# Dividing the attention weights by their sums on ScalarE instead of VectorE in a two-layer hybrid encoder

## The edit

VectorE still adds the sink's term to the sums and inverts them, and now raises a new semaphore, `s_rd`, at that point. The multiplication of the weights by the inverted sums is four `ACT.Copy` activations on ScalarE, one for each head, with the inverted sum as the scale of each row. For a group inside the layer's sequence they stand on ScalarE behind the exponentials of the next group. For the first and the last group of a layer they stand ahead of ScalarE's copy of the transposed weights. TensorE's wait for the divided weights is the same semaphore, `s_tn`, raised by ScalarE.

```diff
@@ semaphores
+        s_rd = sem("attention_sums_inverted")
@@ ScalarE, attention(l)
+                grp = {x[0]: x for x in groups(l)}
+
+                def normalise(n):
+
+                    _, s, q, nk, _ = grp[n]
+                    act.wait_ge(s_rd, n + 1)
+                    pr = prob_of(s, q, nk)
+                    for c in range(AH // 2):
+                        ins = nc.scalar.activation(pr[:, c, :], pr[:, c, :], ACT.Copy,
+                                                   scale=small_of(s, q, 4)[:, c:c + 1])
+                    ins.then_inc(s_tn, 1)
+
@@ ScalarE, exps
                     es = small_of(s, q, 3)
                     nc.scalar.activation(es, es, ACT.Exp).then_inc(s_ted, 1)
+                    if n > A0[l] + 1:
+                        normalise(n - 1)
                     yield
@@ ScalarE, outputs
                     q0, nq = TILES[s]
+                    if n in (A0[l], A0[l + 1] - 1):
+                        normalise(n)
                     act.wait_ge(s_tp, n + 1)
@@ VectorE, outputs
                     rs, es, rd = (small_of(s, q, i) for i in (2, 3, 4))
-                    pr = prob_of(s, q, nk)
                     dve.wait_ge(s_ted, n + 1)
                     link(v.tensor_tensor(rs, rs, es, ALU.add))
-                    link(v.reciprocal(rd, rs))
-                    v.tensor_tensor(pr, pr, bc(rd, 2, nk), ALU.mult).then_inc(s_tn, 1)
+                    v.reciprocal(rd, rs).then_inc(s_rd, 1)
                     yield
```

## The computation

```python
def _sink_attend(q, k, v, dist, valid, slopes, sink):
    s = jnp.einsum('bcqgrd,bckgd->bcgrqk', q, k).astype(jnp.float32) * (HEAD_DIM ** -0.5)
    s = s - slopes[None, :, :, None, None] * dist[:, None, None]
    s = jnp.where(valid[None, :, None, None, None, :], s, -jnp.inf)
    sk = sink.astype(jnp.float32)[None, None, :, :, None, None]
    m = jnp.maximum(jnp.max(s, axis=-1, keepdims=True), sk)
    p = jnp.exp(s - m)
    p = p / (jnp.sum(p, axis=-1, keepdims=True) + jnp.exp(sk - m))
    return jnp.einsum('bcgrqk,bckgd->bcqgrd', p.astype(v.dtype), v)
```

## Baseline

| | |
|---|---|
| median of three runs | 1878.76 us |
| time of the profiled execution | 1870.65 us |
| its span | 1868.9 us |
| mean granted TensorE clock | 0.971 |
| PE / VectorE / ScalarE / GpSimd busy | 96% / 77% / 45% / 48% |
| granted clock, 110 to 130 us, 130 to 150 us, 150 to 170 us | 0.69, 0.82, 0.84 |
| VectorE busy in those three (of 20 us each) | 15.40, 10.84, 16.97 us |
| ScalarE busy in those three | 5.79, 5.61, 5.07 us |
| PE busy in those three | 16.36, 17.69, 17.23 us |

### Its profile

One profiled execution on the slowest core, in us unless ns is written; L12 is line 12 of the kernel. 1 busy time (PEld: TensorE's weight loads), 2 busy tenths in 40 slices (PEclk: granted clock), 3 DMA queues, 4 the chain that ended last, 5 costly groups with the idle time before them and its releaser, 6 DMA issues.

```text
span 1868.9 us, 39083 instructions
## 1 busy us (share of the span) xinstructions
PE 1786.6 (96%) x14380; PEld 1739.1 (93%) x14380; DVE 1440.9 (77%) x3026; ACT 838.6 (45%) x1772; POOL 902.4 (48%) x635
## 2 busy tenths in 40 slices
PE   9978899999999799999999788999999999999999
PEld 8966899999999799999989767999999999999998
DVE  2686558794499889999956655688653998999997
ACT  6533442112466555455546234512114776555553
POOL 4895460033255757666537974602251333464540
PEclk9978899999999999999999788999999999999999
DMA  5400345699899979999944002458998997999995
GB/s 195 137 2 2 101 159 190 215 408 353 332 383 371 354 297 412 411 418 418 413 152 161 14 2 91 159 194 295 363 398 317 343 343 278 376 394 379 403 396 198
DMA packets 138649, 505.85 MB, mean 271 GB/s; under 512 B 15392, under 2 KB 15520, under 8 KB 138272
## 3 DMA queue, kind: packets, MB, share of 16 engines
q1 hardware_dynamic: 87840, 319.68, 46.2%
q0 software_dynamic: 50688, 184.57, 25.6%
HBM read 503.14 MB, written 1.05 MB: 270 GB/s over the span
## 4 chain that ended last, share of the span: by engine, by line
PE 73%; DVE 17%; DMA 4%; issue 3%; ACT 2%; POOL 1%; SPq 0%; ACTq 0%; DVEq 0%; POOLq 0%
PE ps L1096 72%; DMA w<-v_c 3%; DVE arena L2146 2%; DVE rows_w L1929 2%; DVE onehots_i L2078 2%; DVE w_lo L2130 1%; DVE rows_x L1929 1%; DVE arena L2099 1%; POOL rows_w L715 1%; DVE x_hi L2122 1%; DVE x_lo L1642 1%; DVE x L1649 1%; DVE arena L1694 1%; ACT w_hi L785 1%; DVE arena L1664 0%
## 5 line engine op out<-in xcount | busy, mean ns | idle before, releaser
L1096 PE MATMUL ps<-x_hi,w_hi 128*128 128x352 f32 (+2 forms) x2544 | 721.6, 343 | 19.7 <-DVE x_lo L1642 11.1
L1096 PE MATMUL ps<-x_hi,w_lo 128*128 128x176 f32 (+2 forms) x2544 | 648.3, 255 | 0.0
L1096 PE MATMUL ps<-x,w 128*128 128x176 f32 x4096 | 628.2, 313 | 0.0
L1096 PEld LDWEIGHTS ps<-x,w 128*128 128x128 f32 x4096 | 613.1, 191 | 0.3 <-issue 0.2
L1096 PEld LDWEIGHTS ps<-x_hi,w_hi 128*128 128x128 f32 x2544 | 480.8, 189 | 32.2 <-DVE x_hi L2122 7.7
L1096 PEld LDWEIGHTS ps<-x_hi,w_lo 128*128 128x128 f32 x2544 | 487.2, 192 | 0.0
L785 ACT CAST w_hi<-w 128x1024 fp32r<-128x1024 f32 x318 | 334.2, 1051 | 316.7 <-DMA w<-v_c 230.1
L715 POOL DMA_INDIRECT arena<-v_c,sel x176 | 317.4, 1803 | 220.1 <-DVE arena L2146 191.1
L683 POOL TENSOR_TENSOR w_lo<-w,w_hi 128x1024 fp32r<-128x1024 f32 x90 | 221.9, 2478 | 212.1 <-ACT w_hi L785 212.1
L2130 DVE TENSOR_TENSOR w_lo<-w,w_hi 128x1024 fp32r<-128x1024 f32 x228 | 278.9, 1223 | 28.8 <-ACT w_hi L785 28.4
L715 POOL DMA_INDIRECT rows_w<-ur_c,sel x116 | 138.1, 1191 | 184.2 <-DVE sel L1929 172.4
(11 more groups left out here) (194 smaller groups left out, 1776.4 us busy)
## 6 DMA issues: line engine op xcount, KB each, us to landing
w<-u_c SPq DMA_DIRECT2D x256, 512.0 KB, 6.1
w<-v_c SPq DMA_DIRECT2D x256, 512.0 KB, 6.5
w<-w_c SPq DMA_DIRECT2D x84, 512.0 KB, 3.5
arena<-v_c,sel POOLq DMA_INDIRECT x176, 8.2
arena<-keys_c SPq DMA_DIRECT2D x2, 1024.0 KB, 8.4
arena<-mix_c SPq DMA_DIRECT2D x2, 964.0 KB, 8.4
rows_w<-ur_c,sel POOLq DMA_INDIRECT x116, 7.8
h<-h SPq DMA_DIRECT2D x2, 544.0 KB, 4.6
```

Of the source, the lines that this page charges most:

```text
L1096: return nc.tensor.matmul(out_, lhsT, rhs, start=start, stop=stop, skip_group_check=True)
```

## On the chip

The kernel now needs 1.0% more time.

The changed kernel took 1896.18 us (median of 7 runs, 1886.93 to 1897.74) against 1879.02 us before (median of 7, 1869.7 to 1887.09): a ratio of 1.0101, 95% interval 1.0079 to 1.0124, or about 17 to 19 us slower. The prediction had 1891 us, range 1879 to 1900 us, and slower as the likeliest outcome.

What follows compares the result with a forecast made beforehand. No engine alone was the bound; TensorE, VectorE and ScalarE work in lockstep, waiting through the division. Later transposes cost 15 us over both layers, VectorE's release returns 2 to 3: +13 us on 1878.76, so 1891 us, range 1879 to 1900.

Steps and rivals of the forecast that it cites:

- Layer 0: Attention and recurrence in the first layer: delayed transposes were to lose 7 to 8 us there.
- layer 1: Attention and recurrence in the second layer, with four large groups: a loss about as much as the first layer's.
- The direction and its mechanism: Transposes start later, behind the next group's exponentials plus ScalarE's copies; slower by over 0.5% was given 67%.
- The copies: A group's four on ScalarE, between sums and transposes: 0.9 us for 144 keys, 1.15 us for 208.
- groups 0 and 1 together: The two small groups of the first layer: a delay of 1 us together.
- group 2: First layer: transposes start at about 140.0 instead of 138.07 us, 1.9 us later.
- group 3: First layer: transposes start at about 157.6 instead of 156.34 us, 1.3 us later.
- group 4: First layer: transposes start at about 173.4 instead of 171.26 us, 2.1 us later.
- group 5: Last group of the first layer: waits first for ScalarE's copies of the recurrence's output, put at 1.5 us.
- its earlier release: VectorE without the multiplications gives back perhaps 2 to 3 us where it alone held the chain.
- The rival of the prediction: Recurrence's slack takes up most delays, freed VectorE shortens the chain: about 1877 us; within 0.5% had 28%.

## Afterwards

### Why the prediction was right in direction and short in size

Attention runs in groups. Layer 0 has groups 0 to 5, of which 0 and 1 are small (16 queries), and layer 1 has four large ones. The stretch of a layer is the time in which attention and the recurrence run side by side, from VectorE's reciprocal of the key norms to its first low part of the mixed tokens.

**The main cause.** The change puts the release of TensorE at the end of a longer row of work, and the kernel took 1896.18 us instead of 1879.02 us. Before, VectorE multiplied the weights in one instruction of 0.76 to 1.02 us (large groups) and TensorE could transpose them at once. Now, for a group inside a layer's sequence, TensorE waits until ScalarE has finished the exponentials of the next group, which this group doesn't need, and then four copies of together 1.32 or 1.53 us. TensorE's program has the recurrence's matmuls behind the transposes, so they come later as well. Measured parts: with the wait for the next exponentials alone, and the division left on VectorE, the kernel took 1.0028 times its time; with ScalarE releasing TensorE but the four copies left out, 1.0058; with the copies, 1.0101, and 1.0127 when measured again. None of these accounts for the whole. Putting the copies ahead of the exponentials brought it only to 1.0077: there the exponentials were late instead, by 1.6 us for the one group looked at in layer 0.

**The direction and its mechanism held.** The prediction said that what moves is the start of the transposes, to the end of the next group's exponentials plus the copies. In the trace after, the idle time before each group's transposes ended with ScalarE's copies, in all ten groups.

**Layer 1 was sized right, in sum.** The prediction put layer 1 at about as much as the 7 to 8 us of layer 0. Its stretch went from 95.2 to 102.5 us, 7.3 us more, and the other two traces of the changed kernel had 102.3 us each. A part of the agreement was luck: before the change VectorE's maxima of the third group met a stall of 2.1 us there, after it they didn't. The timeline of VectorE in layer 1, before:

```profile
1109.88 2.26 DVE L1702 TENSOR_TENSOR arena<-arena,vecs 128x4 f32<-128x4 f32 x1
```

and after, the same step:

```profile
1131.85 0.16 DVE L1719 TENSOR_TENSOR arena<-arena,vecs 128x4 f32<-128x4 f32 x1
```

**The copies were undersized.** The prediction took 0.9 us for 144 keys and 1.15 us for 208, from four plain copies of 128 columns that took 0.72 us. They took 1.32 and 1.53 us, about 0.4 us more for each of eight large groups, 3.2 us in all. The plain copies have no operand that holds a number for each row; these have one, the inverted sum. The Trainium skill, page "ScalarE: Activation LUTs", section "What ACT_TABLE_LOAD costs", gives 186 ns + 0.833 ns a column for an instruction with plain numbers, about 93 ns more for each such operand, and an overlap of about 93 ns from one to the next; for 208 columns that is an estimate of 452 ns for one and 1.53 us for four. The trace agrees: the longest copy took 471 ns, and four in a row took 1.53 us.

**Layer 0 was undersized, and this is the step that failed.** The prediction gave it 7 to 8 us. The stretch went from 99.0 to 118.1 us, to 118.1 us again in a second trace, and to 110.7 us in a third, in which GpSimd was held back by 0.27 us. That is 11.8 to 19.2 us more. The first two are of executions of 1897 us (eight of the changed kernel's eleven runs took 1894 to 1898 us), the third of a shorter one (1886.38 us). The table gives how much each group's transposes fell further behind the kernel before, counted from the start of the stretch:

| us | predicted | first trace | second | third |
|---|---|---|---|---|
| groups 0 and 1 together | 1 | 1.7 | 3.2 | 1.7 |
| group 2 | 1.9 | 3.8 | 4.4 | 3.7 |
| group 3 | 1.3 | 6.4 | 4.1 | -0.9 |
| group 4 | 2.1 | 3.3 | 3.6 | 3.4 |
| group 5 | 1.5 | 3.2 | 3.2 | 3.2 |
| sum | 7.8 | 18.4 | 18.5 | 11.1 |

Groups 2, 4 and 5 came out 1.2 to 2.5 us above their terms in every trace. For group 4, TensorE's wait grew by 2.5 us (1.10 to 3.60), and 216 matmuls ahead of it took 0.8 us longer. For group 5 there had been no wait and now there was one of 1.90 us. Group 3 ranges from -0.9 to 6.4 us by the trace. The prediction passed a delay on at its own size and took the work beside it as unchanged. Two things changed that work, the second in two of the three traces.

The first is TensorE's clock. The timeline of PE in the kernel before, between the transposes of groups 1 and 2:

```profile
129.34 7.07 PE L1096 MATMUL ps<-arena 64*64 64x64 f32 x176 [0.15 <-DVE arena L1838]
```

and after:

```profile
130.76 10.00 PE L1113 MATMUL ps<-arena 64*64 64x64 f32 x176
```

The same 176 matmuls took 2.9 us longer, after the 196 ahead of group 1 had taken 0.9 us less (10.75 against 11.65 us). PE had been idle for 2.57 us ahead of group 1's transposes, and for 0.62 us before the change. The second and third traces had 9.92 and 10.00 us behind 3.31 and 2.58 us of idleness. The granted clock in 10 us windows, before (columns: window, its length, PE busy with instructions, granted clock, DMA share, GB/s):

```profile
130.00:140.00 10.00, 7.95 (x177) 0.97 0.01 2
140.00:150.00 10.00, 9.74 (x94) 0.67 0.01 2
150.00:160.00 10.00, 7.23 (x88) 0.68 0.01 2
```

and after:

```profile
130.00:140.00 10.00, 9.42 (x160) 0.66 0.01 2
140.00:150.00 10.00, 7.26 (x82) 0.64 0.01 2
150.00:160.00 10.00, 10.00 (x94) 0.51 0.00 0
```

0.51 is nearly all at the lower of the two levels (1.2 of 2.4 GHz). The Trainium skill, page "TensorE: Matmul & The Clock Gate", section "Part 1: The HAM clock gate", says that the chip sets this clock by how busy the engine has been; by that rule a longer wait can be paid a second time in the matmuls behind it, and the three traces of the changed kernel agree. Filling the waits with matmuls of zeros brought the changed kernel from 1.0101 to 1.0051 and the kernel before to 0.9982, so at face value about 0.3% of the kernel's time was lost through the clock by the change, about as much as the uncertainty of that figure. The idle time just before doesn't fix the outcome, though. With one wait more on TensorE and nothing moved, PE was idle for 1.52 us there and the 176 matmuls took 7.07 us. With the copies alone on ScalarE it was idle for 1.52 us too, and with the copies ahead of the exponentials for 0.47 us, and in both the last 156 of them alone took 9.28 us. Their timelines of PE, in this order:

```profile
130.06 9.28 PE L1111 MATMUL ps<-arena 16*64 16x16 f32 x156 [0.62 <-ACT arena L887]
...
130.32 9.28 PE L1113 MATMUL ps<-arena 16*64 16x16 f32 x156 [0.39 <-ACT arena L889]
```

So in these runs the slow matmuls are seen in all three traces of the changed kernel, behind 2.57 to 3.31 us of idleness, but also without the change. Later, 216 matmuls that took 12.00 us before took 19.14 us without the division and 11.90 us with the one wait more, where PE had been idle for 5.28 and 4.46 us ahead of them. How much of the 2.9 us is the change's doing isn't shown.

The second is a collision. GpSimd begins three subtractions of 128 x 1024 behind its convolution at about 157 us, at its own pace. The timeline of GpSimd (POOL) after:

```profile
156.56 6.96 POOL L684 TENSOR_TENSOR w_lo<-w,w_hi 128x1024 fp32r<-128x1024 f32 x3
```

Before the change, VectorE had finished the maxima of group 4 at 153.8 us. Now they fell beside these subtractions, in the timeline of VectorE after:

```profile
159.21 1.01 DVE L1717 TENSOR_REDUCE arena<-arena 128x4 f32<-128x832 f32 x1
160.26 0.98 DVE L1718 TENSOR_TENSOR arena<-arena 128x4 f32<-128x4 f32 x1
161.28 2.26 DVE L1719 TENSOR_TENSOR arena<-arena,vecs 128x4 f32<-128x4 f32 x1
163.57 0.17 DVE L1720 TENSOR_SCALAR arena<-arena 128x4 f32<-128x4 f32 x1
163.78 0.16 DVE L1721 TENSOR_TENSOR arena<-vecs,arena 128x4 f32<-128x4 f32 x1
```

These five took 4.7 us (and 6.5 us in the second trace) against 2.3 us before. The second and third of the five (L1718 and L1719) ended at 161.24 and 163.54 us, just where GpSimd's second subtraction gave way to the third (begun at 161.18 us) and where the third ended (163.52 us). The exponentials that waited for them, in the timeline of ScalarE:

```profile
163.97 0.56 ACT L870 ACTIVATE arena<-arena 128x208 f32<-128x208 f32 x1 [10.34 <-DVE arena L1721]
```

In the kernel before, VectorE's long steps beside the subtractions were ones that nobody waited for:

```profile
158.24 2.47 DVE L1842 SCALAR_TENSOR_TENSOR arena<-arena,vecs 128x272 f32<-128x272 f32 x1
160.74 2.32 DVE L1844 TENSOR_SCALAR arena<-arena,vecs 128x272 f32<-128x272 f32 x1
```

The Trainium skill, page "SBUF — State Buffer", section "Who interferes with whom", says that a VectorE instruction with two inputs in SBUF contends with a GpSimd instruction that reads SBUF. The trace agrees: a step on 128 x 4 took 2.26 us beside the subtractions and 0.16 us elsewhere. In the second trace a step with a single input of 128 x 4 (L1720) took 2.27 us there too. Holding the subtractions back was tried, but the delayed group came early in that trace and nothing was left to hold back, so the price of this collision, 2.4 to 4.2 us by the rows, is read and not isolated.

**VectorE gave back little, as said.** The prediction allowed 2 to 3 us for its earlier release. VectorE was 16.8 us less busy over the kernel, and no run shows a gain from it: with the multiplications gone and only a small copy for TensorE to wait for, the kernel still took 1.0058 times its time. How much it gave back was not measured by itself. The rival of the prediction was a stretch that absorbs the delays and stays within 0.5% of its time. The stretch did the opposite: TensorE's waits grew from 1.67, 2.77 and 1.10 us to 2.74, 7.36 and 3.60 us for groups 2 to 4, and these groups' transposes began 5.4, 11.9 and 15.2 us later.

### What to carry to other kernels

Where several engines pass a small piece of work around in lockstep, an engine that is 45% busy is not free: ask what stands ahead of the moved step in that engine's own order, and who is released by its end. Here an engine that was 77% busy was relieved of 10 us, and the kernel became 17 us slower. When a delay falls on TensorE, look at what it does to the granted clock of the matmuls behind it, and at what the delayed steps of the other engines will then run beside. Price an instruction of ScalarE with a number for each row from one that has such an operand, not from a plain copy.

### What the runs showed of the hardware that was not expected

Work that the result doesn't need made the kernel faster: 84 matmuls of zeros in TensorE's waits took the changed kernel from 1.0101 to 1.0051. In the kernel before, 36 of them took it from 1 to 0.9982, with an interval (0.9965 to 1.0000) that reaches 1. Equal instruction streams behave differently by the clock: the same 216 matmuls took 11.21 to 13.00 us in eight traces and 18.80 and 19.14 us in two, where the granted clock was 0.50 between 160 and 170 us. A VectorE step on 128 x 4, of 0.16 us elsewhere, lasted up to 2.27 us beside GpSimd's subtractions and ended when one of them ended.
